# Hybrid attention and convolution layer on eight cores: sums of squares as trees, the last down unit in column halves, and three pieces of work at other places in their queues

## The chip, the cores and the metric

The kernel runs on the 8 cores of one Trainium2 chip (two dies of four cores). The time is device microseconds of the slowest core; 447.69 us is the median of three runs of the kernel before. Rows of the profile come from one profiled execution, and from its slowest core, core 3, unless they say otherwise.

## The reference

One layer of a decoder trunk on x (1, 1024, 1024), all in float32. What matters here:

- `xn = rms_norm(x)`, and `z = xn @ w_in` gives q, k and v of three attention groups (window 128, 512 and 2048 with dilation 1, 4 and 16, four heads of 128 each), the value and gate of a convolution module, the query of a cross-attention into 256 memory tokens, and three branch gates.
- In each group q and k are RMS-normed per head, scores take a bias by distance, and a softmax runs over all three groups' keys.
- The three branches, each projected and gated, are summed, multiplied by `w_out` and added to x; that is h.
- `h + ConvFFN(rms_norm(h))`: an up-projection to 2 x 2816 channels, a causal depthwise convolution over 3 rows, `silu(gate) * value`, and a down-projection back to 1024.

## The kernel before, in words

Each core makes 128 rows of the output. Two more rows (the halo, which the convolution of width 3 looks back on) make 130, 30 more make 160 for the convolution of width 31; keys and values of the core's whole past are made by each core itself. Features lie on partitions and rows on columns for most of the work.

The work is a list of steps (`plan()`), and all five engines walk it, each with its own program by step number `it`. TensorE (PE) runs the step's matmuls, and the other engines mostly treat the result of the step before. Step kinds are "k" and "v" (keys or values of one tile of 128 tokens), "features" (q, gates, branches, out, up) and a few special ones (score, turn, mix, apply). Weights come as units of 2 x 128 rows by 512 columns (512 KB) through a ring of buffers, in an order that `plan()` fixes. SyncE's queue (SP) issues every load, and before each it waits until the buffer's former unit has been used.

A unit for tokens, or of the down-projection, is split into two parts whose products are summed: ScalarE (ACT) makes `whi` (`split_hi`, L736 or L730), a rounded copy, and VectorE (DVE) makes `wlo` (`split_lo`, L747 or L743), the rest. x is split alike. PE then needs three matmuls in place of one (`three`, L894 to L896). `split_lo` is called by DVE in the step that `plan()` gives the unit (`by_slot`), and PE waits for `w_lo` ahead of each unit. A step of tokens has four units (i = 0 to 3), each with two k blocks of three matmuls of 512 columns. Feature steps multiply in full float32, and each such matmul is two instructions (L1176).

Keys: ACT squares the tile (L1077), DVE sums the squares per head (`k_dve_sum`, L1083), GpSimd (POOL) makes the mean (`k_ms`, L1088) and the power -1/2 (`k_rstd`, L1092), DVE scales (`k_normed`, L1098), PE transposes it in the middle of its next step (L1116). In DVE's program the sum comes first in a step, then the low part of one weight unit, then the scaling.

The places that the change and the prediction touch, in order of time:

- **The own rows' norm.** ACT squares own (8 blocks of 160 columns, L1051), DVE sums the 8 blocks with one reduction (`own_dve_sum`, L1055) at the end of step OWN_IT - 1, and PE sums over partitions with a matmul against ones (`own_pe`, L1045) after the second unit (i = 1) of step OWN_IT. Behind the reduction DVE has the next `k_sum`.
- **q's square sums.** After a query step, ACT squares q and rounds the squares (L1226), DVE makes their low part (L1230), and PE multiplies both by ones (`q_pe_sums`, L1236 and L1237) in the middle of the next step, after i = 1. There are four queries: three are followed by a step of keys, the one for the memory by a features step. ACT takes the root, and DVE the reciprocal in two halves (L1251), one of them a step later, and scales q (L1257).
- **The scores.** At step SCORE_IT, DVE adds the bias to the scores (L1322 to L1329), makes two low parts, takes the maxima of four heads (`max_dve`, L1346), adds the bias of the two halo rows (`scores_halo_dve`, L1335 to L1339) and takes their maximum. In the next step it makes the low parts of the third and fourth unit of V (L747), then the probabilities. PE meanwhile makes the convolution's value and begins on V's first tile with the first two units. Behind that tile comes a small product for the pair of rows ahead of the window (`pair_pe`, L820), which writes bank 0 and so waits for the halo's addition.
- **h's norm.** DVE adds the residual, scales, and sums 8 blocks of 130 squares with one reduction (L1792). PE sums over partitions (`h_sum_pe`, L1814) after the third unit of the first up step.
- **The up steps** (11 of them). ACT makes the convolution's first tap and its bias for four blocks of 128 channels (`up_act_base`, L1853) and signals once, after the fourth. DVE adds two more taps (`up_dve_taps`, L1864: four blocks, a wait for its own result, four blocks). ACT makes silu (L1872), DVE the product (L1879), ACT its high part (L1885), DVE its low part (L1889, `g_lo`). PE multiplies with the down units two steps later (`down_pe`): per step two units, one for each half of the output's 1024 columns, in banks 4 and 5, summed over all 11 steps.
- **The end.** After the last two `down_pe`, DVE adds each bank to h (`h_rows`) into `out_sb` (L2231, 512 columns each), and SP stores each half (256 KB) as it comes.

```
dve.wait_ge(split_used, UPS[-1].down_units[j].m + 1)
nc.vector.tensor_tensor(out_sb[:, cols], psum[:, 4 + j, :], h_rows[:, cols], ALU.add).then_inc(out_ready, 1)
```

Of the kernel before, what the change touches and what calls it, by code (L numbers as in the profile page):

```python
# [21 lines left out]
CW = NH * HD  # L22
# [65 lines left out]
BACK_TILE = S // P - 1  # L88
CROSS = NG
B_ATT, B_CONV, B_CROSS = range(3)  # L90
OWN_SQUARED, OWN_SUMMED, OWN_TOTALLED, OWN_ROOTED, OWN_INVERTED = range(1, 6)
PAIRS_SQUARED, PAIRS_SUMMED, PAIRS_TOTALLED, PAIRS_MEANED, PAIRS_RSTD = range(1, 6)
(LN_HALVED, LN_ADDED, LN_TOTAL, LN_CENTRED, LN_SQUARED, LN_SQ_HALVED, LN_SQ_ADDED, LN_VAR_TOTAL, LN_ROOTED, LN_INVERTED, LN_NORMED,
 LN_SILU) = range(1, 13)
# [252 lines left out]
def build_program(nc):  # L347
# [63 lines left out]
    with ExitStack() as ctx:  # L411
# [161 lines left out]
        def sem(name):  # L573
            return ctx.enter_context(nc.semaphore(name))
# [38 lines left out]
                             "h_turned", "h_copied"))  # L613
        up_base, up_taps, up_freed, up_silu, up_gated, g_hi, g_lo = (
            sem(n) for n in ("up_base", "up_taps", "up_freed", "up_silu", "up_gated", "g_hi", "g_lo"))
        out_ready, out_stored = sem("out_ready"), sem("out_stored")

        def col(c):
            return vecs[:, c:c + 1]
# [4 lines left out]
        def feature(it, *whats):  # L624
            st = step(it, "features")
            return st if st and st.what in whats else None
# [7 lines left out]
        def block(pair, f, first, rows, width=ROWS):  # L634
            off = f % 2 * width + first
            return psum[:, 2 * pair + f // 2, off:off + rows]
# [350 lines left out]
        def tokens_pe(pe, st):  # L987
            if st.it == PAIR_IT + 2:
                bank = 0
            else:  # L990
                bank = 4 + state["tok"] % 2
                state["tok"] += 1
            st.bank = bank
            wait_banks(pe, bank)
            what = "memx" if st.g == CROSS else "x"
            pe.wait_ge(xt_lo, X_TILE[what, st.tile].m + 1)
            hi, lo = tile_parts(what, st.tile)
            for i, e in enumerate(st.units):
                pe.wait_ge(w_lo, e.m + 1)
                for kk in range(UNIT_K):  # L1000
                    k = i * UNIT_K + kk
                    mm = three(psum[:, bank, :], [hi[:, k], lo[:, k]], unit_parts(e, kk), k == 0, k == KT - 1)
                if st.closes:
                    mm.then_inc(split_used, 1)
                elif i == len(st.units) - 1:
                    mm.then_inc(tok_done, 1)
                if "pair" in st.jobs and i == 3:
                    pair_pe(pe, st)
                if i == 1 and feature(st.it - 1, "q"):
                    q_pe_sums(pe, steps[st.it - 1])  # L1010
                if i == 1 and "own" in st.jobs:
                    own_pe(pe)
                if i == 1 and st.kind == "k" and step(st.it - 1, "k") and "pair" in steps[st.it - 1].jobs:
                    kp_pe_turn(pe, steps[st.it - 1])
                if i == 0 and st.kind == "k" and step(st.it - 2, "k") and "pair" in steps[st.it - 2].jobs:
                    kp_pe_total(pe, steps[st.it - 2])
                if "lines" in st.jobs:
                    if i == 0:
                        pairs_pe(pe)
                        lines_pe(pe)  # L1020
                    elif i == 2:
                        lines_pe_turn(pe)
                for n, prev in enumerate(turned_in(st.it)):
                    if i == (2 if st.it == PAIR_IT + 2 else 0 if st.it == PAIR_IT + 3 and n == 0 else 3):
                        k_pe_turn(pe, prev)
            if st.kind == "k":
                frees([bank], (k_scaled, st.i + 1))
            else:
                frees([bank], (v_copied, st.i + 1))
# [22 lines left out]

        def own_dve_sum(dve):
            dve.wait_ge(own_norm, OWN_SQUARED)
            nc.vector.tensor_reduce(own_sum[:], own_sq[:].rearrange("p k r -> p r k"), AX.X, ALU.add).then_inc(own_norm, 1)  # L1055

        def own_act_root(act):
            act.wait_ge(own_norm, OWN_TOTALLED)
# [721 lines left out]
        def out_dve(dve, st):  # L1780
            wait_features(dve, st)
            dve.wait_ge(residual_loaded, 16)
            ks = slice(st.j * 4, st.j * 4 + 4)
            nc.vector.tensor_tensor(h_t[:, ks].rearrange("p (b f) r -> p b (f r)", b=2), pair_view(st.pair),
                                    x_t[:, ks].rearrange("p (b f) r -> p b (f r)", b=2), ALU.add).then_inc(h_done, 1)
            dve.wait_ge(h_done, st.j + 1)
            dve.wait_ge(valid_loaded, 16)
            for k in range(4 * st.j, 4 * st.j + 4):
                nc.vector.scalar_tensor_tensor(hw[:, k], h_t[:, k], col(V_FFN_NORM + k), valid_sb[:], ALU.mult, ALU.mult).then_inc(hw_done, 1)
            if st.j:  # L1790
                dve.wait_ge(h_squared, 2)
                nc.vector.tensor_reduce(h_sum[:], h_sq[:].rearrange("p k r -> p r k"), AX.X, ALU.add).then_inc(h_summed, 1)  # L1792

        def out_act(act, st):
            if st.j == 0:
# [14 lines left out]

        def h_sum_pe(pe):
            wait_banks(pe, 7)
            pe.wait_ge(h_summed, 1)
            nc.tensor.matmul(psum[:, 7, 0:ROWS], ones[:], h_sum[:], start=True, stop=True).then_inc(h_total, 1)  # L1814

        def ffn_root_act(act):
# [29 lines left out]
        def up_act_base(act, st):  # L1846
            wait_features(act, st)
            if st.c == 0:
                act.wait_ge(first_scaled, 1)
            if st.c >= FFN_BUFS:  # L1850
                act.wait_ge(up_gated, st.c - 1)
            for f in range(4):
                b = nc.scalar.activation(conv_up[:, st.c % FFN_BUFS, f], block(st.pair, f, 0, OWN), ACT.Identity,  # L1853
                                         bias=col(V_FB + up_channel(st, f)), scale=up_weight(st, f, FFN_W - 1))
            b.then_inc(up_base, 1)

        def up_dve_taps(dve, st):
            dve.wait_ge(up_base, st.c + 1)
            for back in range(1, FFN_W):
                if back > 1:  # L1860
                    dve.wait_ge(up_taps, (FFN_W - 2) * st.c + back - 1)
                for f in range(4):
                    total = conv_up[:, st.c % FFN_BUFS, f]
                    t = nc.vector.scalar_tensor_tensor(total, block(st.pair, f, back, OWN), up_weight(st, f, FFN_W - 1 - back),  # L1864
                                                       total, ALU.mult, ALU.add)
                    if f == 3:
                        t.then_inc(up_taps if back < FFN_W - 1 else up_freed, 1)
# [19 lines left out]
        def up_dve_lo(dve, st):  # L1887
            dve.wait_ge(g_hi, st.c + 1)
            nc.vector.tensor_tensor(g_t[1][:, st.c % G_BUFS], gated[:, st.c % FFN_BUFS],  # L1889
                                    g_t[0][:, st.c % G_BUFS].bitcast(F32), ALU.subtract).then_inc(g_lo, 1)  # L1890

        def down_pe(pe, st):
            pe.wait_ge(g_lo, st.c + 1)
            if st.c == 0:
                wait_banks(pe, 4, 5)
            for j, e in enumerate(st.down_units):
                pe.wait_ge(w_lo, e.m + 1)
                for kk in range(UNIT_K):
                    mm = three(psum[:, 4 + j, :], [half[:, st.c % G_BUFS, kk] for half in g_t], unit_parts(e, kk),
                               st.c == 0 and kk == 0, st.c == len(UPS) - 1 and kk == UNIT_K - 1)  # L1900
                mm.then_inc(split_used, 1)
# [10 lines left out]
        with nc.Block() as blk:  # L1912
# [34 lines left out]
            def _(sp):  # L1947
                sp.dma_start(norm_w[:], norms).then_inc(norms_loaded, 16)
                for e in ring:
# [23 lines left out]
                    if e.n == LOAD_RESIDUAL:  # L1973
                        sp.wait_ge(native_used, steps[APPLY_IT[-1]].units[-1].i + 1)
                        sp.dma_start(x_t[:], x_own.rearrange("p (k r) -> p k r", k=KT)[:, :, 0:ROWS]).then_inc(residual_loaded, 16)
                for j in range(2):
                    sp.wait_ge(out_ready, j + 1)
                    sp.dma_start(out[:, j * CW:(j + 1) * CW], out_sb[:, j * CW:(j + 1) * CW]).then_inc(out_stored, 16)
                sp.wait_ge(out_stored, 32)

            @blk.scalar
            def _(act):
# [138 lines left out]
            def _(dve):  # L2121
# [8 lines left out]
                for it in range(N + 1):  # L2130
# [15 lines left out]
                        own_dve_invert(dve)  # L2146
                    if OWN_IT < it <= OWN_IT + 2:
                        own_dve_scale(dve, range(KT)[4 * (it - OWN_IT - 1):4 * (it - OWN_IT)])
                    low = [e for e in by_slot[it] if e.kind != "row" and not low_on_pool(e)] if it < N and it != MIX_IT else []
                    if it == SCORE_IT:  # L2150
                        scores_dve(dve)
                    for n, e in enumerate(low):
# [31 lines left out]
                    if it == SCORE_IT:  # L2184
                        for n in range(NH):
                            max_dve(dve, n)
                        scores_halo_dve(dve)
                        max_dve(dve, NH)
                    if it == SCORE_IT + 1:
# [35 lines left out]
                        ffn_norm_dve(dve)  # L2225
                        first_scale_dve(dve)
                dve.wait_ge(h_copied, 2)
                for j in range(2):
                    cols = slice(j * CW, (j + 1) * CW)
                    dve.wait_ge(split_used, UPS[-1].down_units[j].m + 1)  # L2230
                    nc.vector.tensor_tensor(out_sb[:, cols], psum[:, 4 + j, :], h_rows[:, cols], ALU.add).then_inc(out_ready, 1)  # L2231


# [55 lines left out]
```

## Time and profile before

| | us |
|---|---|
| median of 3 runs | 447.69 (447.61 to 447.88) |
| the profiled execution's own time | 448.06 |
| its span, first to last instruction, slowest core | 446.2 |
| spans of the 8 cores | 443.5 to 446.2 |
| TensorE busy, matmul | 435.7 (98%) |
| VectorE busy | 241.3 (54%) |
| ScalarE busy | 191.7 (43%) |
| GpSimd busy | 61.6 (14%) |
| DMA, mean | 239 GB/s |

1.8 us of the execution's time lie outside the span. A matmul's record reaches to its modelled end, so matmuls overlap in the records; the distance between two starts is what one of them costs the stream, and a distance larger than usual is a stall.

### The profile page before, as it was taken

To read this page: it belongs to the slowest core of one execution; us is meant where nothing else is said; L and a number is where in the kernel's file an instruction comes from. 1 tells how busy PE (TensorE), PEld (TensorE's weight loads), DVE (VectorE), ACT (ScalarE), POOL (GpSimd) and SP (SyncE) were. 2 spreads that over 40 slices of the span, in tenths; PEclk is the share of its full clock that TensorE was granted. 3 is DMA by queue.
4 is the path that set the end of the run, shared out by engine and by line. 5 is a ranking of instruction groups with operands and counts; after the bars stand their busy time and mean duration, and the time that the engine had idled before them with its cause. 6 is when DMAs were issued, how large, how long until landed. Compare 5 with 4: busy or idle time off the path is not lost.

```text
span 446.2 us, 7848 instructions; the slowest of 8 cores (443.5 to 446.2 us)
## 1 busy us (share of the span) xinstructions
PE 435.7 (98%) x3128; PEld 394.9 (88%) x3128; DVE 241.3 (54%) x510; ACT 191.7 (43%) x352; POOL 61.6 (14%) x92
## 2 busy tenths in 40 slices
PE   6999999999999999999999999999999999999996
PEld 6777867999869878999999989889999999999995
DVE  2635384425842899188991902163247755555444
ACT  4575782334423583487114111482025644343341
POOL 1076531622315300000000002000000000000000
PEclk9899999999999999999999999999999999999999
DMA  7999944519626499646799995969999999996001
GB/s 197 315 312 271 288 136 130 161 38 363 189 106 231 148 303 344 214 130 199 251 332 313 323 324 185 319 221 303 319 321 336 336 324 313 355 331 223 2 2 47
DMA packets 32769, 106.62 MB, mean 239 GB/s; under 512 B 5547, under 2 KB 6971, under 8 KB 32699
## 3 DMA queue, kind: packets, MB, share of 16 engines
q1 hardware_dynamic: 31580, 101.92, 70.3%
q10 hardware_dynamic: 1152, 4.19, 3.1%
q8 instruction: 25, 0.41, 0.4%
q14 instruction: 12, 0.10, 0.1%
HBM read 105.53 MB, written 0.55 MB: 238 GB/s over the span
## 4 chain that ended last, share of the span: by engine, by line
PE 69%; DVE 9%; issue 9%; DMA 5%; POOL 5%; ACT 2%; SPq 0%; POOLq 0%; ACTq 0%; DVEq 0%
PE psum L1176 39%; PE psum L894 6%; PE psum L896 5%; PE psum L895 5%; PE psum L1542 5%; DMA raw<-x_tiles 4%; PE psum L1583 3%; DVE wlo L747 2%; POOL k_rstd L1092 2%; DMA raw<-w_units 2%; POOL s_att L2095 1%; DVE neg_max L1346 1%; PE psum L820 1%; POOL k_ms L1088 1%; DVE q_rstd L1251 1%
## 5 line engine op out<-in xcount | busy, mean ns | idle before, releaser
L1176 PE MATMUL psum<-own,raw 128*128 128x130 f32 (+1 forms) x768 | 92.4, 279 | 0.0
L1176 PEld LDWEIGHTS psum<-own,raw 128*128 128x128 f32 x768 | 90.4, 191 | 0.6 <-issue 0.4
L1176 PEld LDWEIGHTS psum<-hn,raw 128*128 128x128 f32 x640 | 72.8, 191 | 1.3 <-issue 0.7
L1176 PE MATMUL psum<-hn,raw 128*128 128x130 f32 x640 | 73.0, 275 | 0.5 <-DVE hn L1828 0.5
L894 PE MATMUL psum<-wlo,x_hi 128*128 128x512 f32 x120 | 49.0, 408 | 0.9 <-DVE wlo L747 0.9
L896 PE MATMUL psum<-whi,x_lo 128*128 128x512 f32 x120 | 47.0, 391 | 0.0
L895 PE MATMUL psum<-whi,x_hi 128*128 128x512 f32 x120 | 46.9, 390 | 0.0
L1864 DVE SCALAR_TENSOR_TENSOR conv_up<-psum,vecs,conv_up 128x128 f32<-128x128 f32 x88 | 24.8, 345 | 36.9 <-ACT conv_up L1853 36.5
L747 DVE SCALAR_TENSOR_TENSOR wlo<-raw,norm_w,whi 128x512 fp32r<-128x512 f32 x48 | 33.4, 750 | 8.9 <-ACT whi L736 8.9
L736 ACT ACTIVATE whi<-raw,norm_w 128x512 fp32r<-128x512 f32 x48 | 31.2, 721 | 4.2 <-DMA raw<-w_units 3.9
L1622 DVE SCALAR_TENSOR_TENSOR conv_sum<-u,vecs,conv_sum 128x130 f32<-128x130 f32 x120 | 32.3, 347 | 0.0
L894 PEld LDWEIGHTS psum<-wlo,x_hi 128*128 128x128 f32 x120 | 22.6, 188 | 7.3 <-issue 2.1
L1853 ACT ACTIVATE conv_up<-psum,vecs 128x128 f32<-128x128 f32 x44 | 16.6, 459 | 27.2 <-PE psum L1176 24.1
L1077 ACT ACTIVATE k_sq<-psum 128x512 f32<-128x512 f32 x17 | 10.1, 597 | 42.1 <-PE psum L896 40.3
L896 PEld LDWEIGHTS psum<-whi,x_lo 128*128 128x128 f32 x120 | 22.5, 188 | 5.0
L895 PEld LDWEIGHTS psum<-whi,x_hi 128*128 128x128 f32 x120 | 22.6, 188 | 3.9
L743 DVE TENSOR_TENSOR wlo<-raw,whi 128x1024 fp32r<-128x1024 f32 x22 | 25.9, 1219 | 0.0
L1083 DVE TENSOR_REDUCE k_sum<-k_sq 128x4 f32<-128x512 f32 x17 | 11.5, 679 | 25.3 <-ACT k_sq L1077 25.3
L1098 DVE TENSOR_TENSOR k_normed<-psum,k_rstd 128x512 f32<-128x512 f32 x17 | 11.7, 691 | 24.2 <-POOL k_rstd L1092 24.2
L730 ACT CAST whi<-raw 128x1024 fp32r<-128x1024 f32 x22 | 22.8, 1051 | 2.5 <-PE psum L896 2.5
L1542 PE MATMUL psum<-p_t,x_class 128*128 128x204 f32 x128 | 22.3, 337 | 0.0
L1542 PEld LDWEIGHTS psum<-p_t,x_class 128*128 128x128 f32 x128 | 21.4, 190 | 0.7
(266 smaller groups left out, 668.0 us busy)
## 6 DMA issues: line engine op xcount, KB each, us to landing
raw<-w_units SPq DMA_DIRECT2D x166, 512.0 KB, 9.5
raw<-x_tiles SPq DMA_DIRECT2D x8, 512.0 KB, 15.1
raw<-x_rows SPq DMA_DIRECT2D x8, 512.0 KB, 15.7
x_class<-x_classes ACTq DMA_DIRECT2D x8, 512.0 KB, 13.0
s_att<-bias_lines SPq DMA_DIRECT2D x24, 64.0 KB
raw<-mem_rows SPq DMA_DIRECT2D x2, 512.0 KB, 7.6
raw<-mem_tiles SPq DMA_DIRECT2D x2, 512.0 KB, 4.0
own<-x_own SPq DMA_DIRECT2D x1, 640.0 KB, 17.0
```

The source lines that it names most:

```text
L730: nc.scalar.copy(whi[:, e.m % SPLIT], raw_of(e)).then_inc(w_hi, 1)
L736: hi = nc.scalar.activation(whi[:, e.m % SPLIT, kk], raw_of(e)[:, kk], ACT.Copy, scale=norm_w[:, c:c + 1])
L743: nc.vector.tensor_tensor(lo, src, hi, ALU.subtract).then_inc(w_lo, 1)
L747: part = nc.vector.scalar_tensor_tensor(lo[:, kk], src[:, kk], norm_w[:, c:c + 1], hi[:, kk], ALU.mult, ALU.subtract)
L894: nc.tensor.matmul(dst, lhs[0], rhs[1], start=first, stop=False, skip_group_check=True)
L895: nc.tensor.matmul(dst, lhs[0], rhs[0], start=False, stop=False, skip_group_check=True)
L896: return nc.tensor.matmul(dst, lhs[1], rhs[0], start=False, stop=last, skip_group_check=True)
L1176: mm = nc.tensor.matmul(block(st.pair, f, 0, st.rows, st.rows), raw_of(e)[:, kk, f * P:(f + 1) * P], rhs[:, k, 0:st.rows], start=k == 0 an ...
L1542: mm = nc.tensor.matmul(heads[:, :, f * SEG:f * SEG + PXW], x_class[:, n, k * P:(k + 1) * P], p_t[:, n].rearrange("p h s -> p (h s)"), sta ...
L1622: nc.vector.scalar_tensor_tensor(conv_sum[:, f], src, weight, conv_sum[:, f], ALU.mult, ALU.add).then_inc(conv_done, 1)
L1853: b = nc.scalar.activation(conv_up[:, st.c % FFN_BUFS, f], block(st.pair, f, 0, OWN), ACT.Identity, bias=col(V_FB + up_channel(st, f)), sc ...
L1864: t = nc.vector.scalar_tensor_tensor(total, block(st.pair, f, back, OWN), up_weight(st, f, FFN_W - 1 - back), total, ALU.mult, ALU.add)
```

## The change

- `own_dve_sum` and the sum over `h_sq` become three additions each (8 blocks into 4, into 2, into 1) with a wait between them. `OWN_HALVED` and `OWN_QUARTERED` shift the counts of `own_norm`.
- `q_pe_sums` runs after i = 2 in a step of tokens, where it ran after i = 1. In features steps it stays.
- DVE makes the low parts of step SCORE_IT + 1 within SCORE_IT, between the four heads' maxima and the halo's additions.
- `up_act_base` signals after each of its four blocks, and `up_dve_taps` waits for two blocks at a time in its first round.
- The last down unit is done in two halves of 256 columns. Columns 256 to 511 of bank 5, as summed over the ten steps before, are added to `h_rows` by DVE on their own; PE computes the last step's part for them into bank 6, and then the last step's part for columns 0 to 255 on top of bank 5. DVE ends with three additions (512, 256 and 256 columns) and SP with three stores.

```
 def own_dve_sum(dve):
     dve.wait_ge(own_norm, OWN_SQUARED)
-    nc.vector.tensor_reduce(own_sum[:], own_sq[:].rearrange("p k r -> p r k"), AX.X, ALU.add).then_inc(own_norm, 1)
+    nc.vector.tensor_tensor(own_sq[:, 0:4], own_sq[:, 0:4], own_sq[:, 4:8], ALU.add).then_inc(own_norm, 1)
+    dve.wait_ge(own_norm, OWN_HALVED)
+    nc.vector.tensor_tensor(own_sq[:, 0:2], own_sq[:, 0:2], own_sq[:, 2:4], ALU.add).then_inc(own_norm, 1)
+    dve.wait_ge(own_norm, OWN_QUARTERED)
+    nc.vector.tensor_tensor(own_sum[:], own_sq[:, 0], own_sq[:, 1], ALU.add).then_inc(own_norm, 1)
...
 tokens_pe:
-                if i == 1 and feature(st.it - 1, "q"):
+                if i == 2 and feature(st.it - 1, "q"):
                     q_pe_sums(pe, steps[st.it - 1])
...
 up_act_base:
             for f in range(4):
-                b = nc.scalar.activation(...)
-            b.then_inc(up_base, 1)
+                nc.scalar.activation(...).then_inc(up_base, 1)
 up_dve_taps:
-            dve.wait_ge(up_base, st.c + 1)
             for back in range(1, FFN_W):
                 if back > 1:
                     dve.wait_ge(up_taps, (FFN_W - 2) * st.c + back - 1)
                 for f in range(4):
+                    if back == 1 and f % 2 == 0:
+                        dve.wait_ge(up_base, 4 * st.c + f + 2)
...
+        LAST_A, LAST_B = slice(0, CW // 2), slice(CW // 2, CW)
+        def last_down_pe(pe, st, e):
+            wait_banks(pe, 6)
+            for cols, dst in ((LAST_B, psum[:, 6, LAST_A]), (LAST_A, psum[:, 5, LAST_A])):
+                if cols is LAST_A:
+                    pe.wait_ge(last_added, 1)
+                for kk in range(UNIT_K):
+                    mm = three(dst, [half[:, st.c % G_BUFS, kk] for half in g_t], [part[:, cols] for part in unit_parts(e, kk)],
+                               cols is LAST_B and kk == 0, kk == UNIT_K - 1)
+                mm.then_inc(split_used, 1)
...
 vector program:
-  low = [...] if it < N and it != MIX_IT else []
+  low = [...] if it < N and it not in (SCORE_IT + 1, MIX_IT) else []
...
                     if it == SCORE_IT:
                         for n in range(NH):
                             max_dve(dve, n)
+                        for e in by_slot[SCORE_IT + 1]:
+                            split_lo(dve, e)
                         scores_halo_dve(dve)
                         max_dve(dve, NH)
...
+                dve.wait_ge(split_used, UPS[-2].down_units[1].m + 1)
+                nc.vector.tensor_tensor(h_rows[:, cols_b], psum[:, 5, LAST_B], h_rows[:, cols_b], ALU.add).then_inc(last_added, 1)
+                dve.wait_ge(split_used, last)
+                nc.vector.tensor_tensor(out_sb[:, 0:CW], psum[:, 4, :], h_rows[:, 0:CW], ALU.add).then_inc(out_ready, 1)
+                dve.wait_ge(split_used, last + 1)
+                dve.wait_ge(last_added, 1)
+                nc.vector.tensor_tensor(out_sb[:, cols_b], psum[:, 6, LAST_A], h_rows[:, cols_b], ALU.add).then_inc(out_ready, 1)
+                dve.wait_ge(split_used, last + 2)
+                nc.vector.tensor_tensor(out_sb[:, cols_a], psum[:, 5, LAST_A], h_rows[:, cols_a], ALU.add).then_inc(out_ready, 1)
```

The sum over `h_sq` is changed in the same way as `own_dve_sum`, and `h_sum_pe` waits for 3 instead of 1. SP stores the output's columns 0 to 511, then 768 to 1023, then 512 to 767.

## Rows read from the trace of the kernel before

**Rows 1.** The page's first part: busy time, share of the span, instructions.

```profile
PE 435.7 (98%) x3128; PEld 394.9 (88%) x3128; DVE 241.3 (54%) x510; ACT 191.7 (43%) x352; POOL 61.6 (14%) x92
```

**Rows 2.** Timeline, 52 to 65 us: start us, us, engine, line, operation, [idle before <-releaser].

```profile
57.39 2.50 DVE L1055 TENSOR_REDUCE own_sum<-own_sq 128x160 f32<-128x1280 f32 x1
...
58.41 2.70 ACT L736 ACTIVATE whi<-raw,norm_w 128x512 fp32r<-128x512 f32 x4 [0.24 <-PE psum L896]
...
59.28 0.39 PE L896 MATMUL psum<-whi,x_lo 128*128 128x512 f32 x1
59.81 0.67 DVE L1083 TENSOR_REDUCE k_sum<-k_sq 128x4 f32<-128x512 f32 x1
...
59.98 0.51 PE L1045 MATMUL psum<-own_sum,ones 128*128 128x160 f32 x2 [0.32 <-issue]
...
60.40 1.40 DVE L747 SCALAR_TENSOR_TENSOR wlo<-raw,norm_w,whi 128x512 fp32r<-128x512 f32 x2
...
60.65 1.20 POOL L1088 TENSOR_SCALAR k_ms<-k_sum,eps_x 128x4 f32<-128x4 f32 x1 [6.61 <-DVE k_sum L1083]
...
62.87 0.39 PE L896 MATMUL psum<-whi,x_lo 128*128 128x512 f32 x1
...
63.81 0.63 PE L1116 MATMUL psum<-ident,k_normed 128*128 128x128 f32 x4 [0.56 <-DVE k_normed L1098]
```

**Rows 3.** Groups by line and shape, VectorE: an addition of 130 columns.

```profile
L1634 DVE TENSOR_TENSOR product<-product 128x130 f32<-128x130 f32 x1 | 0.3, 294 | 0.0
```

**Rows 4.** The instructions of line 1088: duration ns min/median/max, first to last start.

```profile
L1088 POOL TENSOR_SCALAR k_ms<-k_sum,eps_x x15: 266/268/1200, 24.3 to 136.5; 128x4 f32<-128x4 f32 x15
```

**Rows 5.** Timeline, 109 to 119 us.

```profile
114.63 0.68 POOL L1088 TENSOR_SCALAR k_ms<-k_sum,eps_x 128x4 f32<-128x4 f32 x1 [8.53 <-DVE k_sum L1083]
```

**Rows 6.** Timeline, 119 to 127 us: the third query's square sums.

```profile
122.35 0.39 PE L896 MATMUL psum<-whi,x_lo 128*128 128x512 f32 x1
...
123.12 0.39 PE L1236 MATMUL psum<-q_sq_hi,ones_r 128*128 128x260 f32 x1 [0.38 <-ACT k_t L1139]
...
123.34 0.29 PE L1237 MATMUL psum<-q_sq_lo,ones_r 128*128 128x260 f32 x1
...
123.46 0.28 PE L1236 MATMUL psum<-q_sq_hi,ones_r 128*128 128x260 f32 x1
```

**Rows 7.** Timeline, 157 to 170 us: the halo's scores and V's first tile.

```profile
160.14 0.33 DVE L1335 TENSOR_TENSOR s_halo<-psum,s_halo 128x130 f32<-128x130 f32 x1
...
161.81 2.73 DVE L747 SCALAR_TENSOR_TENSOR wlo<-raw,norm_w,whi 128x512 fp32r<-128x512 f32 x4
...
162.01 0.39 PE L896 MATMUL psum<-whi,x_lo 128*128 128x512 f32 x1
...
163.27 0.50 PE L894 MATMUL psum<-wlo,x_hi 128*128 128x512 f32 x1 [0.87 <-DVE wlo L747]
...
166.25 1.92 PE L820 MATMUL psum<-raw,pairs 128*32 128x512 f32 x16
```

**Rows 8.** Timeline, 332 to 341 us: h's norm.

```profile
333.49 2.06 DVE L1792 TENSOR_REDUCE h_sum<-h_sq 128x130 f32<-128x1040 f32 x1
...
337.72 0.39 PE L1814 MATMUL psum<-h_sum,ones 128*128 128x130 f32 x2
```

**Rows 9.** Timeline, 425 to 447 us: the last up step and the end.

```profile
434.28 1.51 ACT L1853 ACTIVATE conv_up<-psum,vecs 128x128 f32<-128x128 f32 x4 [3.04 <-PE psum L1176]
...
435.83 2.29 DVE L1864 SCALAR_TENSOR_TENSOR conv_up<-psum,vecs,conv_up 128x128 f32<-128x128 f32 x8 [4.12 <-ACT conv_up L1853]
...
439.33 0.39 PE L896 MATMUL psum<-whi,g_lo 128*128 128x512 f32 x1
...
439.98 0.50 PE L894 MATMUL psum<-wlo,g_hi 128*128 128x512 f32 x1 [0.26 <-DVE g_lo L1889]
...
443.04 0.69 DVE L2231 TENSOR_TENSOR out_sb<-psum,h_rows 128x512 f32<-128x512 f32 x1 [0.60 <-PE psum L896]
```

**Rows 10.** DMA view, 440 to 447 us: packets, MB, share of 16 engines' time.

```profile
q1 hardware_dynamic: 288, 0.52, 19.3%
```

More of the change, by code:

```diff
@@ L90 @@
 B_ATT, B_CONV, B_CROSS = range(3)
-OWN_SQUARED, OWN_SUMMED, OWN_TOTALLED, OWN_ROOTED, OWN_INVERTED = range(1, 6)
+OWN_SQUARED, OWN_HALVED, OWN_QUARTERED, OWN_SUMMED, OWN_TOTALLED, OWN_ROOTED, OWN_INVERTED = range(1, 8)
 PAIRS_SQUARED, PAIRS_SUMMED, PAIRS_TOTALLED, PAIRS_MEANED, PAIRS_RSTD = range(1, 6)
@@ L615, in build_program @@
             sem(n) for n in ("up_base", "up_taps", "up_freed", "up_silu", "up_gated", "g_hi", "g_lo"))
-        out_ready, out_stored = sem("out_ready"), sem("out_stored")
+        out_ready, out_stored, last_added = sem("out_ready"), sem("out_stored"), sem("last_added")
         def col(c):
@@ L1791, in out_dve @@
                 dve.wait_ge(h_squared, 2)
-                nc.vector.tensor_reduce(h_sum[:], h_sq[:].rearrange("p k r -> p r k"), AX.X, ALU.add).then_inc(h_summed, 1)
+                nc.vector.tensor_tensor(h_sq[:, 0:4], h_sq[:, 0:4], h_sq[:, 4:8], ALU.add).then_inc(h_summed, 1)
+                dve.wait_ge(h_summed, 1)
+                nc.vector.tensor_tensor(h_sq[:, 0:2], h_sq[:, 0:2], h_sq[:, 2:4], ALU.add).then_inc(h_summed, 1)
+                dve.wait_ge(h_summed, 2)
+                nc.vector.tensor_tensor(h_sum[:], h_sq[:, 0], h_sq[:, 1], ALU.add).then_inc(h_summed, 1)
         def out_act(act, st):
@@ L1812, in h_sum_pe @@
             wait_banks(pe, 7)
-            pe.wait_ge(h_summed, 1)
+            pe.wait_ge(h_summed, 3)
             nc.tensor.matmul(psum[:, 7, 0:ROWS], ones[:], h_sum[:], start=True, stop=True).then_inc(h_total, 1)
@@ L1852, in up_act_base @@
             for f in range(4):
-                b = nc.scalar.activation(conv_up[:, st.c % FFN_BUFS, f], block(st.pair, f, 0, OWN), ACT.Identity,
-                                         bias=col(V_FB + up_channel(st, f)), scale=up_weight(st, f, FFN_W - 1))
-            b.then_inc(up_base, 1)
+                nc.scalar.activation(conv_up[:, st.c % FFN_BUFS, f], block(st.pair, f, 0, OWN), ACT.Identity,
+                                     bias=col(V_FB + up_channel(st, f)), scale=up_weight(st, f, FFN_W - 1)).then_inc(up_base, 1)
         def up_dve_taps(dve, st):
-            dve.wait_ge(up_base, st.c + 1)
             for back in range(1, FFN_W):
@@ L1897, in down_pe @@
                 pe.wait_ge(w_lo, e.m + 1)
+                if st is UPS[-1] and j:
+                    last_down_pe(pe, st, e)
+                    continue
                 for kk in range(UNIT_K):
@@ L1975, in _ @@
                         sp.dma_start(x_t[:], x_own.rearrange("p (k r) -> p k r", k=KT)[:, :, 0:ROWS]).then_inc(residual_loaded, 16)
[L1976 to L1979, printed above, removed]
+                for n, cols in enumerate((slice(0, CW), slice(CW + CW // 2, 2 * CW), slice(CW, CW + CW // 2))):
+                    sp.wait_ge(out_ready, n + 1)
+                    sp.dma_start(out[:, cols], out_sb[:, cols]).then_inc(out_stored, 16)
+                sp.wait_ge(out_stored, 48)
             @blk.scalar
@@ L2148, in _ @@
                         own_dve_scale(dve, range(KT)[4 * (it - OWN_IT - 1):4 * (it - OWN_IT)])
-                    low = [e for e in by_slot[it] if e.kind != "row" and not low_on_pool(e)] if it < N and it != MIX_IT else []
+                    low = [e for e in by_slot[it] if e.kind != "row" and not low_on_pool(e)] if it < N and it not in (SCORE_IT + 1, MIX_IT) else []
                     if it == SCORE_IT:
@@ L2227, in _ @@
                 dve.wait_ge(h_copied, 2)
[L2228 to L2231, printed above, removed]
+                last = UPS[-1].down_units[1].m
+                cols_b, cols_a = slice(CW + CW // 2, 2 * CW), slice(CW, CW + CW // 2)
+                dve.wait_ge(split_used, UPS[-2].down_units[1].m + 1)
[7 more added lines that the diff above has]
+                nc.vector.tensor_tensor(out_sb[:, cols_a], psum[:, 5, LAST_A], h_rows[:, cols_a], ALU.add).then_inc(out_ready, 1)
 def kernel(**inputs):
```

## The prediction

> **What bounds the kernel now.** I read the page's busy times first: PE is busy for 98% of the span, no other engine for more than 54% [rows 1]. So PE sets the end, and a stage is worth what PE stalls in it. The view of PE's waits comes second: it is short, names DVE results in nearly every line behind the start, and names no transfer. SP's own waits are mostly for PE, so the loads follow PE and would come earlier with it. The timelines around each wait come third. There the reader is to see two starts of PE with a hole between them, and which instruction of DVE or POOL ends just ahead of the second.
>
> One matmul of 512 columns costs the stream 0.23 us: after the restart at 439.98 twelve of them run until DVE starts at 443.04, which is 3.06 us; less 0.39 for the last one's record, 0.11 for the restart and 0.04 for the signal, eleven distances share 2.52 [rows 9]. The restart is a cost of its own: the first matmul behind a wait is recorded with 0.50 where others have 0.39 [rows 7, 9], and behind the square sums' wait with 0.39 where others have 0.28 [rows 6]. A stall that goes gives back its hole and some 0.11.
>
> **The own rows' norm (A).** PE's hole is 59.98 - 59.28 - 0.23 = 0.47 us, and the reduction ends 0.09 before its end, at 59.89 [rows 2]. A second hole hangs on it: `k_sum` follows on DVE (ends 60.48), then `k_ms`, the root, the scaling, and PE starts the transposes at 63.81, a hole of 63.81 - 62.87 - 0.23 = 0.71 [rows 2]. Three additions of 640, 320 and 160 columns replace 2.50 us. An addition of 130 columns takes 0.294 [rows 3], one of 512 takes 0.69 [rows 9]: 1.04 ns a column and 0.16 fixed, so 0.82, 0.49 and 0.33, with two waits of 0.04 a total of 1.72. That is 0.78 less; the sum is there at 59.11. PE wants it at 59.51, so the first hole goes whole: 0.47.
>
> `k_sum` then ends at 59.70 and `k_ms` can start at 59.87, the same 0.17 behind. Of the second hole, what is left depends on `k_ms`. It took 1.20 here, beside two low parts of DVE that started 0.25 ahead of it and ended 0.05 ahead of its end, while its median over 15 is 0.27 [rows 2, 4]. After the change the low parts start at 59.79, since their high part is ready by 58.41 + 2.70 / 2 = 59.76 [rows 2]. Bounds: if `k_ms` waits for both low parts, it ends at 59.79 + 1.40 + 0.05 = 61.24, which is 0.61 earlier than now, and A is 0.61 in all. If it waits for neither, A is 0.47 + 0.71 = 1.18. The third row lies between: at 114.63 it took 0.68 in a like place [rows 5]; then PE's transposes come at about 62.9, and A is 0.9. I take 0.9.
>
> The timeline shows a GpSimd instruction, 0.27 by its median, recorded with 1.20 beside DVE instructions with two inputs in SBUF, and held through both of them [rows 2, 4]. The Trainium skill, SBUF — State Buffer, section "SBUF: two separate sides", has this as an exclusive lock, against a GpSimd instruction that reads SBUF: the one that starts first holds it for its whole length, and the other waits. By that rule alone `k_ms` would be held by the first low part only, end near 60.8, and A would be an estimated 1.0; the row of 1.20 speaks against one part only. The same rule speaks against the tree, whose additions have two inputs in SBUF where the reduction had one.
>
> The tree holds up nothing here: GpSimd is idle for 6.61 us ahead of `k_ms` [rows 2].
>
> **The sum of h's squares (B).** Nothing. The reduction ends at 333.49 + 2.06 = 335.55 and PE takes it at 337.72 [rows 8], with no hole ahead; the first up step's products and eight transposes on PE hide it. Without that cover the tree would save PE about 0.5.
>
> **q's square sums (C).** Only the third query has a hole: 123.12 - 122.35 - 0.23 = 0.54, and 0.11 of restart: 0.65 [rows 6]. Six matmuls later, at about 123.97, the low part of the squares, there by 123.12, is waiting with 0.8 to spare. What moves behind it: ACT's roots, the first reciprocal on DVE, and the banks 6 and 7. For the first query the reciprocal would end some 0.1 after the next `k_sum` wants to start; PE takes that chain's result 1.6 us after it is ready. The bounds are 0.3, if a later wait takes half, and 0.65. I take 0.65. The fourth query is unmoved.
>
> **V's low parts (D).** The hole is 163.27 - 162.01 - 0.23 = 1.03, with restart 1.14 [rows 7]. The low parts of V's third and fourth unit start at 161.81; ahead of the halo's work they could start at 160.2, so the third unit's is there after two of the four instructions, 160.2 + 1.4 = 161.6. PE wants it at 162.24. The fourth is there at 162.9, PE wants it at 163.6. The hole goes. What is queued behind: the halo's additions end near 163.8 instead of 161.04. They free bank 0, which PE now writes at 166.25 [rows 7] and then at 165.1: 1.3 to spare. The halo's exponential on ACT comes 0.7 later; its probabilities are the last of five sets on DVE, whose total work is the same. PE reaches the transposes of the probabilities 4 us after they are ready now. Bounds 0.5 and 1.14; I take 1.14.
>
> **The base in steps (E).** In ten of the eleven up steps PE doesn't wait for the chain: nothing. In the last it does: 439.98 - 439.33 - 0.23 = 0.42, with restart 0.53 [rows 9]. ACT's four blocks take 1.51 and DVE's eight taps 2.29 behind them. With a signal per block DVE starts two taps at 435.1, waits for the fourth block at 435.8, and does two; the first round then ends 0.51 earlier. PE can restart at 439.47 and wants to at 439.56, so the whole 0.53 goes, barely. Bounds 0.3 (if DVE and ACT hinder each other in PSUM) and 0.53; I take 0.53.
>
> **The last unit in halves (F).** PE: twelve matmuls of 256 columns in place of six of 512. The distance at 260 columns is 123.46 - 123.34 = 0.12, own weight load included [rows 6], so the last record ends 11 x 0.12 + 0.28 = 1.60 after the unit's start, where it is 5 x 0.23 + 0.39 = 1.54 now. DVE: 256 columns cost 0.16 + 256 x 1.04 ns = 0.43 where 512 cost 0.69 [rows 9]. Gain 0.26 - 0.06 = 0.20. The added sum over bank 5 runs in the 1.4 us in which PE does the first unit of the last step; if that cover were gone it would cost 0.43. The third store is issued while DVE is busy. The last store is half as large: two stores of 256 KB took 19.3% of 7 us on 16 engines, 0.68 each [rows 10], so half of one is 0.34. Bounds of that term are 0 and 0.34; since the queue's packets are what the row shows, I take 0.34. F is 0.54.
>
> **Sum.** 0.9 + 0.65 + 1.14 + 0.53 + 0.54 = 3.76 us, against the profiled execution's 448.06 (446.2 of span and 1.8 around it): 444.3. That execution lies 0.37 over the median of the runs, 447.69, so the median becomes 443.9.
>
> **Rivals.**
> - *`k_ms` waits for both low parts.* For it: it does so now in this place. Against it: at 114.63 it does not. A is 0.61, the median 444.2. Chance 0.2.
> - *A gap is refilled.* Half of C and of D comes back as a wait on DVE or POOL further on, for instance for bank 0, since PE comes closer to DVE by 2.7 us in all. Against it: margins of 0.6 to 1.6 above. 443.9 + 0.32 + 0.57 = 444.8. Chance 0.13.
> - *The end doesn't shorten.* Taps and base hinder each other and the last store takes as long as before: E 0.3, F 0.2. 443.9 + 0.23 + 0.34 = 444.5. Chance 0.1.
> - *Slower: in the last unit, weight loads and matmuls don't overlap.* Each of the twelve matmuls then runs as behind a wait, 0.39 [rows 6], with its load ahead of it, 394.9 / 3128 = 0.13 [rows 1]: 0.52 each, 6.2 where 1.4 is planned, so 443.9 + 4.8 = 448.7, 1.0 slower than before. It decides from 0.51 per matmul on. Against it: the distance of 0.12 in rows 6, loads included. Chance 0.02.
>
> My forecast has 0.55. The range of 8 in 10 takes in the first three rivals at their prices, up to 444.8, and 0.2 for two at once; below, A at 1.18 gives 443.6, and 0.4 more allow for what single executions differ by (0.37 between the profiled one and its median): 443.2 to 445.0. A change of 0.2% is 0.9 us, about what a measurement of this kernel can tell from none. All cases but the last, and some unnamed, are faster than that: faster 0.95, same 0.02, slower 0.03.
>
> **What would show it.** In the profile after: no hole ahead of the matmul of L1045; the transposes at about 62.9 with a hole of 0.3 or less, and `k_ms` at 0.27, 0.7 or 1.2; no wait of PE for the low part of q's squares or for V's `wlo`; PE at the end without a hole, four additions of DVE behind `g_lo`, and the last store issued 0.7 earlier against the last up product. I am wrong if PE's view of waits shows a new line of over 0.3 us between 64 and 440, or if the twelve last matmuls lie further apart than 0.13.

## The result, and the profile after

Six runs of the changed kernel have a median of 445.35 us (443.57 to 446.45), six of the kernel before, taken beside them, 448.02 (447.61 to 449.32). The ratio of the runs is 0.9922, with a 95% interval of 0.9903 to 0.9941: 3.5 us faster, where 3.8 were predicted. The two medians themselves lie 2.7 apart, at the edge of that interval. In a second comparison (e11 below) the ratio is 0.9928. Against the three runs shown ahead of the prediction (447.69) the ratio gives 444.2. The median of the six itself lies at 445.35, above the range's 445.0; single executions of the changed kernel differ by up to 2.9 us. In three of the runs below (e6, e7, e8) the clock of two cores fell to 0.81 for 110 to 160 us in the middle of the kernel; these cores are left out wherever a median over cores is given.

The profiled execution took 444.68, 3.38 less than the one before. The page's first lines of it:

```profile
span 442.9 us, 7869 instructions; the slowest of 8 cores (440.5 to 442.9 us)
...
PE 435.2 (98%) x3134; PEld 396.6 (90%) x3134; DVE 241.7 (55%) x516; ACT 190.4 (43%) x352; POOL 61.6 (14%) x92
```

PE has six instructions more and is busy for 0.5 less than in [rows 1], in a span that is 3.3 shorter. So hardly anything that PE does has become cheaper; it waits less. Its view of waits, in us in total, times, longest:

```profile
PE psum L974 <- ACT whi L736: 2.5, 1, 2.5
PE psum L952 <- DVE ones L2147: 1.1, 1, 1.1
PE psum L1120 <- DVE k_normed L1102: 0.6, 3, 0.2
PE psum L1180 <- DVE hn L1836: 0.5, 1, 0.5
PE psum L958 <- DVE wlo L747: 0.2, 1, 0.2
```

The reader is to see what is missing: no wait for V's `wlo`, none for the square sums, none for `g_lo`. The first line is the start, where PE waits for the first weights. It was 2.2 us on core 3 in the profile before, and it differs from core to core. The granted clock falls there too, to half, for 3.4 us (10.8 to 14.2 us on core 3 before, 12.4 to 15.8 after), on one to five cores of an execution and with every kernel of this study. A row of the whole start on core 3 after: busy us and instructions of PE, PEld, DVE, ACT and POOL, then clock, DMA share and GB/s:

```profile
0.00:20.00 20.00, 16.16 (x78) 14.10 (x79) 10.10 (x17) 9.91 (x13) 1.43 (x8) 0.91 0.88 249
```

PE's transposes just ahead of the own rows' sum start anywhere from 53.2 to 57.5 us, over the cores and executions of this study. That is why the time of a run is a poor ruler for steps of half a microsecond. The better one leaves the start out: **from PE's transposes just ahead of the own rows' sum to the end of the span.** Before it is 389.95 (median of 8 cores, 389.87 to 390.27), after 386.30 (386.19 to 386.80). The change is worth 3.65 us by it, where the sum was 3.76. In a second execution of the changed kernel (label e11 below) it was 386.30 again. An untouched stretch still differs by up to 0.03 or so: ahead of the place that they change, e3, e4 and e5 are 0.01 to 0.03 shorter than the one execution of the kernel before.

**The own rows' norm**, timeline of core 3 after, to be held against [rows 2]:

```profile
56.67 0.63 PE L1120 MATMUL psum<-ident,k_normed 128*128 128x128 f32 x4 [0.16 <-DVE k_normed L1102]
...
57.77 0.82 DVE L1055 TENSOR_TENSOR own_sq<-own_sq 128x640 f32<-128x640 f32 x1
58.62 0.49 DVE L1057 TENSOR_TENSOR own_sq<-own_sq 128x320 f32<-128x320 f32 x1
...
59.14 0.32 DVE L1059 TENSOR_TENSOR own_sum<-own_sq 128x160 f32<-128x160 f32 x1
...
59.39 0.68 DVE L1087 TENSOR_REDUCE k_sum<-k_sq 128x4 f32<-128x512 f32 x1
...
59.65 0.40 PE L896 MATMUL psum<-whi,x_lo 128*128 128x512 f32 x1
...
59.88 0.43 PE L1045 MATMUL psum<-own_sum,ones 128*128 128x160 f32 x2
...
60.15 1.42 DVE L747 SCALAR_TENSOR_TENSOR wlo<-raw,norm_w,whi 128x512 fp32r<-128x512 f32 x2
...
60.24 0.80 POOL L1092 TENSOR_SCALAR k_ms<-k_sum,eps_x 128x4 f32<-128x4 f32 x1 [5.80 <-DVE k_sum L1087]
...
61.12 1.32 POOL L1096 TENSOR_TENSOR k_rstd<-k_ms,minus_half 128x4 f32<-128x4 f32 x1
...
62.70 0.39 PE L896 MATMUL psum<-whi,x_lo 128*128 128x512 f32 x1
...
63.31 0.63 PE L1120 MATMUL psum<-ident,k_normed 128*128 128x128 f32 x4 [0.23 <-DVE k_normed L1102]
```

The additions take 0.82, 0.49 and 0.32, where 0.82, 0.49 and 0.33 were predicted. The distance from 59.65 to 59.88 is the plain 0.23, so the first hole is gone. The second is 63.31 - 62.70 - 0.23 = 0.38 where it was 0.71. `k_ms` started 0.09 behind the first low part and took 0.80, and now the root (`k_rstd`) too is held: it took 1.32.

**V's low parts**, timeline of core 3 after, against [rows 7]:

```profile
159.01 2.81 DVE L747 SCALAR_TENSOR_TENSOR wlo<-raw,norm_w,whi 128x512 fp32r<-128x512 f32 x4
...
161.66 0.36 DVE L1339 TENSOR_TENSOR s_halo<-psum,s_halo 128x130 f32<-128x130 f32 x1
...
162.62 0.82 DVE L1350 TENSOR_REDUCE neg_max<-s_halo 128x1 f32<-128x642 f32 x1
...
163.88 1.92 PE L820 MATMUL psum<-raw,pairs 128*32 128x512 f32 x16
```

PE's product for the pair of rows comes 1.3 us behind the last addition of the halo (162.58), which frees its bank, as worked out.

**The end**, timeline of core 3 after, against [rows 9]:

```profile
431.91 1.51 ACT L1861 ACTIVATE conv_up<-psum,vecs 128x128 f32<-128x128 f32 x4 [3.56 <-PE psum L1180]
...
432.75 2.47 DVE L1872 SCALAR_TENSOR_TENSOR conv_up<-psum,vecs,conv_up 128x128 f32<-128x128 f32 x8 [3.95 <-ACT conv_up L1861]
...
436.60 0.43 DVE L1897 TENSOR_TENSOR g_lo<-gated,g_hi 128x256 fp32r<-128x256 f32 x1 [0.47 <-ACT g_hi L1893]
...
436.96 0.39 PE L896 MATMUL psum<-whi,g_lo 128*128 128x512 f32 x1
437.19 0.39 PE L894 MATMUL psum<-wlo,g_hi 128*128 128x512 f32 x1
...
437.46 0.42 DVE L2256 TENSOR_TENSOR h_rows<-psum,h_rows 128x256 f32<-128x256 f32 x1 [0.43 <-PE psum L896]
...
438.82 0.28 PE L896 MATMUL psum<-whi,g_lo 128*128 128x256 f32 x1
438.94 0.28 PE L894 MATMUL psum<-wlo,g_hi 128*128 128x256 f32 x1
...
440.21 0.43 DVE L2263 TENSOR_TENSOR out_sb<-psum,h_rows 128x256 f32<-128x256 f32 x1 [0.29 <-PE psum L896]
```

The taps begin 0.84 behind the start of ACT's first block, where it was 1.55. `g_lo` ends at 437.03, and PE goes on at 437.19, 0.23 behind the matmul before. Half-width matmuls lie 0.12 apart, each with its own weights. From the end of DVE's last addition, 440.64, to the end of the span it takes 2.24 where it took 2.50.

### The profile page after: what moved, and what is told of

It is laid out like the page before. It is cut to its first block, busy times and chain, and to the rows that moved or that the text cites. A ratio compares the mean times of both kernels' runs of the same rounds, so it can differ in the third digit from the quotient of the medians.

```text
span 442.9 us, 7869 instructions; the slowest of 8 cores (440.5 to 442.9 us)
## 1 busy us (share of the span) xinstructions
PE 435.2 (98%) x3134; PEld 396.6 (90%) x3134; DVE 241.7 (55%) x516; ACT 190.4 (43%) x352; POOL 61.6 (14%) x92
## 4 chain that ended last, share of the span: by engine, by line
PE 80%; issue 8%; POOL 5%; ACT 3%; DVE 2%; DMA 2%; SPq 0%; POOLq 0%; ACTq 0%
PE psum L1180 41%; PE psum L894 7%; PE psum L896 7%; PE psum L895 7%; PE psum L1546 5%; PE psum L1587 3%; DMA raw<-w_units 2%; POOL k_rstd L1096 2%; POOL s_att L2118 1%; ACT whi L736 1%; PE psum L1120 1%; PE psum L958 1%; PE psum L820 1%; PE psum L974 1%; PE psum L978 1%
## 5 line engine op out<-in xcount | busy, mean ns | idle before, releaser
L1872 DVE SCALAR_TENSOR_TENSOR conv_up<-psum,vecs,conv_up 128x128 f32<-128x128 f32 x88 | 25.8, 346 | 35.3 <-ACT conv_up L1861 34.0
```

## The experiments

First each part alone, on the kernel before; then single parts of the changed kernel taken back or carried further. All numbers are the ruler's median over the cores of one execution, the changed kernel's being 386.30 and the one before's 389.95. Each run has one theory and its rivals; the text says which of them the number fits.

**e1, the own rows' tree alone.** The change's `own_dve_sum` in the kernel before.

> The own rows' sum as a tree, alone, on the kernel before. Ruler for this and the next runs: the stretch from PE's transposes just ahead of the own rows' sum (56.3 us before) to the end of the span, which leaves the start-up out; it is 389.9 before and 386.2 after the change. Theory: the two holes of PE, ahead of L1045 and ahead of the next transposes, hang on one DVE chain; the first goes and the second shrinks as k_ms is held by one low part, so the ruler gives -0.9. Rival 1, k_ms held by both low parts: -0.6. Rival 2, the second hole does not hang on the sum: -0.5.

388.99, so -0.96; up to the scores it is -0.91. The hole ahead of L1045 is gone (its start comes 0.48 earlier), and the one ahead of the transposes is 0.38. The theory holds for the chain, and rivals 1 and 2 (-0.6, -0.5) fall; how the 0.96 is made up differs from it, as is shown under A below.

**e2, q's square sums one unit later, alone.**

```
-                if i == 1 and feature(st.it - 1, "q"):
+                if i == 2 and feature(st.it - 1, "q"):
```

> q's square sums one unit later, alone, on the kernel before. Theory: the third query's hole of 0.54 with 0.11 of restart goes and nothing comes back: -0.65 on the ruler. Rival, refilled: the reciprocals come later on DVE and hold k_sum, so half returns as a wait ahead of transposes or of the scores: -0.3.

389.27: -0.68. Up to the scores it is -0.65, so nothing comes back ahead of them. That is the theory.

**e3, V's low parts alone.** The two edits in DVE's program only.

> V's low parts ahead of the halo additions, alone, on the kernel before. Theory: -1.14 on the ruler, and PE's product for the pair of rows does not wait for bank 0. Rival, refilled: PE waits for bank 0 or for the probabilities, -0.6 or less.

388.75: -1.20; up to the product for the pair of rows it is -1.23. That is the theory; nothing is refilled.

**e4, the base in steps, alone.**

> A signal for each block of the up steps' base, alone, on the kernel before. Theory: only the last up step counts, -0.53 on the ruler, all ten others nothing. Rival 1: ACT and DVE hinder each other in PSUM, the taps become longer, -0.3. Rival 2: every up step gains, over 1 us in all.

389.37: -0.58. Up to the last matmul of the last up step it is -0.03, so the ten other steps gave nothing, and one tap took as long as before (a mean of 0.345 before and 0.346 here). That is the theory; both rivals fall.

**e5, the last unit in halves, alone.**

> The last down unit in column halves, alone, on the kernel before (same ruler, 389.9 before). Theory: DVE's last addition 0.26 shorter, PE's last record 0.06 later, the last store 0.34 shorter: -0.54. Rival 1, the store has a fixed time: -0.2. Rival 2, weight loads and half-width matmuls do not overlap: about +4.

389.58: -0.37. On the ruler PE's last record ends 0.01 later, DVE's last addition 0.26 earlier, and only 0.11 comes from the store. Measured from the last unit's first matmul, which leaves out what differs ahead of it, PE's last record ends at 1.59 where it was 1.53, and DVE's last addition at 2.05 where it was 2.25: 0.20 less, as worked out. This lies between theory (-0.54) and rival 1 (-0.2). Rival 2 falls.

The five alone add up to 3.79; together they give 3.65. Each of the five is held against the same execution of the kernel before, whose untouched stretches are up to 0.03 longer, so an estimated 0.1 of the 0.14 between the two comes from counting that excess five times and not once.

**e6, the sum of h's squares as one reduction.** The changed kernel with

```
-  nc.vector.tensor_tensor(h_sq[:, 0:4], h_sq[:, 0:4], h_sq[:, 4:8], ALU.add)
-  ...
+  nc.vector.tensor_reduce(h_sum[:], h_sq[:].rearrange("p k r -> p r k"), AX.X, ALU.add)
...
-  pe.wait_ge(h_summed, 3)
+  pe.wait_ge(h_summed, 1)
```

> The changed kernel with the sum of h's squares as one reduction again (386.2 on the ruler with the tree). Theory: PE takes the sum 2 us after it is there, so 0.0 within 0.1. Rival: DVE's queue behind it (low parts of the down units, then h's root) is late, +0.5.

386.28, against 386.30: nothing, on six cores. That is the theory.

**e7, the right half in one store.**

```
-  for n, cols in enumerate((slice(0, CW), slice(CW + CW // 2, 2 * CW), slice(CW, CW + CW // 2))):
-      sp.wait_ge(out_ready, n + 1)
+  for ready, cols in ((1, slice(0, CW)), (3, slice(CW, 2 * CW))):
+      sp.wait_ge(out_ready, ready)
...
-  sp.wait_ge(out_stored, 48)
+  sp.wait_ge(out_stored, 32)
```

> The changed kernel, but the right half of the output is stored by one DMA of 256 KB after the last addition, not by two of 128 KB. Theory: the last store's time goes by its bytes, so from the end of DVE's last addition to the end of the span it takes 0.3 more. Rival: a fixed time, no change within 0.1.

386.50, +0.20. From DVE's end to the span's end it is 2.50 (before 2.50, after 2.30, medians over cores). The packet records split it: the last packet ends 1.72 behind DVE with one store of 256 KB and 1.41 with 128 KB, 0.31 less for half the bytes. But from the last packet to SP's next instruction it takes 0.36 to 0.37 on seven cores before and 0.40 to 0.57 on seven cores after, on one core 1.0. So the transfer did shorten by what was worked out, and the signal of its end gives a part back.

**e12, three stores with the long one last**, to see whether the number of stores or the short rows do that.

```
-  for n, cols in enumerate((slice(0, CW), slice(CW + CW // 2, 2 * CW), slice(CW, CW + CW // 2))):
-      sp.wait_ge(out_ready, n + 1)
+  for ready, cols in ((1, slice(0, CW // 2)), (1, slice(CW // 2, CW)), (3, slice(CW, 2 * CW))):
+      sp.wait_ge(out_ready, ready)
```

> The changed kernel, three stores again, but the left half in two of 128 KB and the right half in one of 256 KB, last. From the last packet's end to SP's next instruction it took 0.51 in the changed kernel (three stores, the last two with rows of 1 KB) and 0.38 with two stores of 256 KB. If the number of stores makes that, it is 0.51 here too; if the last store's rows of 1 KB do, 0.38. From DVE's end to the span's end: 2.65 by the first, 2.5 by the second.

Neither number: the last packet ends 1.70 behind DVE, and SP goes on 0.36 to 0.86 later, 0.75 as a median; DVE's end to the span's end is 2.85 (2.45 to 2.99). Rows of 1 KB in the last store are not needed for the delay, so their part of the explanation falls. The number of stores fits the medians over cores: 0.36 or 0.37 in each of the six kernels with two stores (before, e1 to e4, e7), 0.48 to 0.54 in seven kernels and executions with three, and 0.75 here. But single cores with two stores reach 0.74 (e3) and 0.82 (e7), two cores here have 0.36, and nothing explains the 0.75 where 0.51 was expected. What delays the signal stays open.

**e8, the own tree behind `k_sum`.** The changed kernel, with DVE's order turned and PE's matmul one unit later.

```
                     if k_prev:
                         k_dve_sum(dve, prev)
+                        if it == OWN_IT:
+                            own_dve_sum(dve)
...
-                    if it == OWN_IT - 1:
-                        own_dve_sum(dve)
...
-                if i == 1 and "own" in st.jobs:
+                if i == 2 and "own" in st.jobs:
```

> The changed kernel with the own rows' tree behind the next k_sum on DVE, and PE's matmul for it one unit later (after i = 2). Theory: k_ms then starts 1.5 us ahead of the low parts, takes its 0.27 and the root its 1.0, the hole of 0.38 ahead of the transposes goes with its restart, and the own sum is there when PE wants it: -0.5 against the changed kernel. Rival: the hole is not the work of the low parts, and stays at 0.2 or more.

385.88: -0.42. The hole ahead of the transposes is gone. Timeline of core 4:

```profile
55.51 0.68 DVE L1087 TENSOR_REDUCE k_sum<-k_sq 128x4 f32<-128x512 f32 x1
56.11 0.82 DVE L1055 TENSOR_TENSOR own_sq<-own_sq 128x640 f32<-128x640 f32 x1
...
56.37 0.69 POOL L1092 TENSOR_SCALAR k_ms<-k_sum,eps_x 128x4 f32<-128x4 f32 x1 [4.18 <-DVE k_sum L1087]
...
56.96 0.49 DVE L1057 TENSOR_TENSOR own_sq<-own_sq 128x320 f32<-128x320 f32 x1
57.14 1.17 POOL L1096 TENSOR_TENSOR k_rstd<-k_ms,minus_half 128x4 f32<-128x4 f32 x1
```

`k_ms` is clear of the low parts, but takes 0.69 and not the 0.27 expected: now it is the tree's first addition that holds it, and the second the root. The hole is gone all the same, for the chain starts earlier. In the profile after, at 65 us on core 3, the same two instructions stand beside DVE's reciprocal, which has one input, and are not held; so it is on every core of every run here:

```profile
65.35 1.14 DVE L1068 RECIPROCAL own_rstd<-own_std 128x160 f32<-128x160 f32 x1
65.61 0.27 POOL L1092 TENSOR_SCALAR k_ms<-k_sum,eps_x 128x4 f32<-128x4 f32 x1 [2.31 <-DVE k_sum L1087]
65.96 1.01 POOL L1096 TENSOR_TENSOR k_rstd<-k_ms,minus_half 128x4 f32<-128x4 f32 x1
```

So in these rows GpSimd is held beside DVE instructions with two inputs in SBUF, low parts and additions alike, and not beside one with a single input.

**e9, the sum of h's squares taken one unit earlier.** The changed kernel with

```
                 if st.it == FFN_IT and i == 1:
+                    h_sum_pe(pe)
                     h_turn_pe(pe)
-                if st.it == FFN_IT and i == 2:
-                    h_sum_pe(pe)
```

its matmul in bank 5 instead of 7, and ACT's root ahead of its two copies.

> The changed kernel with PE's matmul for the sum of h's squares one unit earlier (after i = 1, ahead of the transposes, in bank 5), and ACT's root ahead of its copies. Theory: with the tree the sum is there at that place (332.6 in the profile after, PE comes at 332.7), so h's root, reciprocal and product come 1.3 us earlier, and the one hole that is left in PE behind the start, 0.54 ahead of the second up step, goes: -0.6 on the ruler (386.3), and what the tree for h gave nothing for becomes of use. Rival: DVE's low parts stand in the way of the reciprocal, and half of the hole stays: -0.3.

385.68: -0.62. Timelines of PE and DVE on core 4:

```profile
333.48 0.46 PE L1821 MATMUL psum<-h_sum,ones 128*128 128x130 f32 x2
...
338.23 1.95 PE L1180 MATMUL psum<-hn,raw 128*128 128x130 f32 x16
```

```profile
333.04 0.29 DVE L1799 TENSOR_TENSOR h_sum<-h_sq 128x130 f32<-128x130 f32 x1
333.25 2.35 DVE L743 TENSOR_TENSOR wlo<-raw,whi 128x1024 fp32r<-128x1024 f32 x2
335.52 0.96 DVE L1831 RECIPROCAL h_rstd<-h_rstd 128x130 f32<-128x130 f32 x1
336.51 1.31 DVE L1836 TENSOR_TENSOR hn<-hw,h_rstd 128x520 f32<-128x520 f32 x2
```

The sum is there at 333.33 and PE takes it at 333.48; the first half of hn is there over a microsecond ahead of 338.23. DVE's low parts do stand between (the reciprocal starts where they end), but they cost nothing here, for both halves of hn wait behind them and the first is still early. The tree for h, worth nothing in the change, has the sum ready at this place. With the one reduction of 2.06 [rows 8] from 331.85 on, where the tree starts here, it would be there at an estimated 333.91, 0.43 behind PE; no run has this place without the tree, so what it is worth here is not shown.

**e11 and e10, the changed kernel and e8 with e9 in it**, side by side on one chip with the kernel before, five rounds.

> The changed kernel itself, beside the kernel before on one chip: the ruler 386.3 (3.65 less than before), the time 3.5 less, so a ratio of 0.992.

> The changed kernel with the own rows' tree behind k_sum (measured -0.4 alone) and the sum of h's squares one unit earlier (expected -0.6): the two are apart in time, so they add up, -1.0 on the ruler against the changed kernel and 4.7 less than before, a ratio of 0.9895. Rival: the weights' transfers do not follow and PE waits for one.

| | ruler | time, median | ratio to before, 95% |
|---|---|---|---|
| before | 389.95 | 448.15 (447.38 to 448.73) | 1 |
| changed (e11) | 386.30 | 444.37 (443.96 to 446.44) | 0.9928 (0.9909 to 0.9948) |
| both on top (e10) | 385.28 | 444.00 (442.86 to 444.36) | 0.9902 (0.9889 to 0.9915) |

On the ruler e10 is 1.02 below the changed kernel and 4.67 below the one before, the two gains added up. By times alone the two intervals overlap, so there e10 is shown to beat the kernel before, not the changed one. PE's waits in e10, core 7, are those of the start and two short ones for `k_normed`'s transposes:

```profile
PE psum L974 <- ACT whi L736: 3.5, 1, 3.5
PE psum L952 <- DVE ones L2147: 1.1, 1, 1.1
PE psum L1120 <- DVE k_normed L1102: 0.3, 2, 0.2
```

No wait for a weight's transfer appears behind the start, so the rival of e10 falls.

## Why the prediction was right, point by point, and where it was not

| term | predicted | alone, on the ruler |
|---|---|---|
| A, own rows | 0.90 | 0.96 |
| B, h's sum | 0 | 0.0 |
| C, q's square sums | 0.65 | 0.68 |
| D, V's low parts | 1.14 | 1.20 |
| E, base in steps | 0.53 | 0.58 |
| F, halves | 0.54 | 0.37 |
| sum | 3.76 | 3.79 |
| together | | 3.65 |

**What bounds the kernel.** Right. Each hole of PE that the view of waits named was worth its length to the end of the kernel, with 0.11 for the restart: in C, D and E the measured gain is above the bare hole (0.54, 1.03, 0.42) and 0.03 to 0.06 above hole and restart, about what untouched stretches differ by.

**A.** That both holes hang on one chain was right, and so was the first hole. The 0.9 fits in part by luck. The step that failed is the second hole: `k_ms` held for 0.68 was to leave 0.3 or less of it, with the transposes at about 62.9. By the numbers that the prediction gives they would come at 63.81 - 1.30 = 62.51, ahead of the 62.63 at which PE wants them, and A would be 1.18; the 0.9 does not follow from the 0.68. What is left out is the root. Behind the `k_ms` of [rows 5] it is held as well, in the timeline of the kernel before:

```profile
115.39 1.32 POOL L1092 TENSOR_TENSOR k_rstd<-k_ms,minus_half 128x4 f32<-128x4 f32 x1
```

In the profile after, `k_ms` took 0.80 and the root 1.32, where it took 1.01 in this place before. The hole is 0.38: it gave 0.33 of its 0.71, and not 0.43. What made up for it in e1 is a restart of 0.08 behind the matmul of L1045, which the term left out, and some 0.07 further on.

The Trainium skill, SBUF — State Buffer, section "SBUF: two separate sides", has the loser wait for the whole of the winner's instruction. In the profile after, `k_ms` ends 0.14 behind the first low part, and in e8 0.13 behind the tree's first addition, which agrees; the 1.20 of [rows 2], through two low parts, goes beyond the one instruction that the rule alone would give.

**C and D.** No wait came back at the places for which margins were worked out (0.8, 0.6, 1.3), and the rival "a gap is refilled" fell with e2 and e3.

**E.** Right, and as tight as said: `g_lo` ends 0.16 ahead of PE's restart. The hindrance of ACT and DVE in PSUM did not appear (e4).

**F.** The mechanism was right and the term of the store mis-sized: 0.34 was put in and 0.11 came (e5 on the ruler; 0.20 in e7's comparison). The step that failed is that a transfer shorter by its packets' time ends the kernel earlier by as much. The packets were 0.31 shorter, and the signal behind them came later. The 0.20 of PE and DVE came as worked out (e5, from the unit's first matmul on). The slower rival, loads and matmuls one after the other, needed 0.51 for each matmul; it was 0.12.

**The total.** 3.65 on the ruler and 3.5 by the ratio against 3.76. Beside the store, A's second hole and what made up for it, no term was off by more than 0.06. That A came out right as a sum is luck in its second half. What the prediction left out is the start: its waits and its stretch of half clock differ between executions by more than any single term here. The range below 445.0 was made from the terms and from one difference of 0.37 between executions; the six runs spread over 2.9.

## What to carry to other kernels

Where one engine is busy all the time, list its holes and price each as hole plus restart; a part that moves work behind or ahead of a hole is worth that and no more, and a faster operation that ends ahead of its taker is worth nothing where it stands (the tree for h, e6); look whether the taker can be moved up to it (e9). Look for the engine beside it that is held up: DVE instructions with two inputs in SBUF held GpSimd's small ones here, and a change of order cured it where a faster instruction did half. Measure steps of half a microsecond between two rows of the trace, from behind the start, and not by the time of a run.

## What the runs showed of the hardware that was not expected

- A GpSimd instruction of 0.27 took 0.69 beside the tree's additions, and beside two low parts 0.80, 0.68 or 1.20, when it started 0.09, 0.19 or 0.25 behind the first of them; the root of 1.01 took up to 1.32.
- The end of a store is signalled late by a varying amount: 0.36 or 0.37 behind the last packet on seven of eight cores before (0.44 on the other), 0.40 to 1.0 in the changed kernel with three stores; other kernels with two stores have up to 0.82 on single cores, and e12 with three has 0.36 on two.
- The clock fell to half for 3.4 us, at 10.8 to 13.8 us, on one to five of the eight cores in each profiled execution, behind PE's wait for the first weights, which was 2.2 us on core 3 before and 2.5 after.
